# Weight sums of the first ordinary pair on GpSimd, input sums one by one on VectorE

### What is the reference?

```python
def conv_ffn(h, w_up, conv_w, conv_b, w_down):          # first block, h: 1024 x 1024, D_FF = 2816
    a, b = jnp.split(h @ w_up, 2, axis=-1)
    a_pad = jnp.pad(a, ((0, 0), (CONV_W - 1, 0), (0, 0)))
    ac = conv_b + sum(conv_w[i] * a_pad[:, i:i + S] for i in range(CONV_W))
    return (jax.nn.gelu(ac) * b) @ w_down
...
    ffn = (jax.nn.silu(h @ ffn_w_gate[l]) * (h @ ffn_w_up[l])) @ ffn_w_down[l]   # second block
```

### Which lines change?

For pair 1 alone, S1, S2, S4 and the joint low part of S1 and S2 go from VectorE's list to GpSimd's, between the low parts that it makes already. ScalarE makes the high part of S1 and S2 ahead of that of T1 (before: behind T1 and A12). VectorE makes T1 and T3, then T1's low part, and only then T2 and its low part. The sums of later pairs stay where they were.

```diff
             low(A11_B11, part(1, 0, 0), 2)
+            pool_steps = Steps(pool, s["pool_step"])
+            pool.wait_ge(s["raw_in1"], 32)
+            pool_steps.link(nc.gpsimd.tensor_tensor(a_sum[:, S1_T1], part(1, 1, 0), part(1, 1, 1), ALU.add))
+            nc.gpsimd.tensor_tensor(a_sum[:, S2_T2], a_sum[:, S1_T1], part(1, 0, 0), ALU.subtract).then_inc(s["s12_made"], 1)
             low(A12_B21, part(1, 0, 1), 2)
+            pool.wait_ge(s["s12_made"], 1)
+            nc.gpsimd.tensor_tensor(s4[:], part(1, 0, 1), a_sum[:, S2_T2], ALU.subtract).then_inc(s["s4_made"], 1)
+            pool.wait_ge(s["high1"], 1)
+            pool.wait_ge(s["s4_made"], 1)
+            nc.gpsimd.tensor_tensor(a_lo[:, S1_T1:S2_T2 + 1], a_sum[:, S1_T1:S2_T2 + 1], a_hi[:, S1_T1:S2_T2 + 1],
+                                    ALU.subtract).then_inc(s["low1"], 1)
             low(A22_T4, part(1, 1, 1), 2)
...
             high_11(1)
+            high_sums(1)
             high_t(S1_T1, T1, "t1_made")
             high_12(1)
-            high_sums(1)
             high_t(S2_T2, T2, "t2_made")
...
             norm_and_low()
-            make_t1_t3_t2()
-            make_s1_s2_s4(1)
+            make_t1_t3()
             low_t(S1_T1, T1, 1)
-            low_s1_s2(1)
+            make_t2()
             low_t(S2_T2, T2, 2)
```

More of the change, by code:

```diff
@@ L959, in feed_forward @@
              "done0 done1 done2 done3 done4 done5 done6 s1_done u2_done u3_done c11_read c12_read c21_read c22_read "
-             "vector_step conv_done activated g_made gt_step gt_made g_stored0 g_stored1 t_stored "
+             "vector_step pool_step conv_done activated g_made gt_step gt_made g_stored0 g_stored1 t_stored "
              "w_high w_low g_high g_low s_step s_made uses_done bank_done down_read x_back00 x_back01 x_back10 x_back11 "
@@ L1441, in low_t, with make_t1_t3 @@
                 tt(b_lo[:, slot], t, b_hi[:, slot], ALU.subtract).then_inc(s["t_low"], 1)
-            def make_t1_t3_t2():
+            def make_t1_t3():
                 dve.wait_ge(s["b_low_p"], 4)
@@ L1447, in make_t1_t3_t2, with make_t2 @@
                 tt(T3, quarter[1][1], quarter[0][1], ALU.subtract).then_inc(s["t3_made"], 1)
+            def make_t2():
                 dve.wait_ge(s["t1_made"], 1)
```

### What does the profiler show before the change?

One profiled execution on the slowest core, in us unless ns is written; L12 is line 12 of the kernel. 1 busy time (PEld: TensorE's weight loads), 2 busy tenths in 40 slices (PEclk: granted clock), 3 DMA queues, 4 the chain that ended last, 5 costly groups with the idle time before them and its releaser, 6 DMA issues. The chain is left out here.

```text
span 3445.4 us, 55937 instructions
## 1 busy us (share of the span) xinstructions
PE 3249.8 (94%) x22553; PEld 2689.2 (78%) x22553; DVE 2013.1 (58%) x3202; ACT 1170.0 (34%) x1980; POOL 883.6 (26%) x502
## 2 busy tenths in 40 slices
PE   8999999999999989999999889978888989999999
PEld 7878888877787777888888667758786768888887
DVE  5852566622886667777787535243434565555685
ACT  3112222121666223333355410344422053333443
POOL 2332333345310532222100323222221332222000
PEclk9999999999899999999999899989988989999999
DMA  4453334334000641333373274310011423323742
GB/s 128 141 188 121 111 122 123 111 108 154 11 9 29 223 149 59 114 106 102 132 248 116 101 205 111 117 69 22 21 40 63 171 73 108 104 92 115 258 133 97
DMA packets 355294, 387.95 MB, mean 113 GB/s; under 512 B 27328, under 2 KB 258290, under 8 KB 353834
## 3 DMA queue, kind: packets, MB, share of 16 engines
q1 hardware_dynamic: 327518, 303.89, 29.0%
q10 hardware_dynamic: 26560, 78.27, 5.9%
q0 software_dynamic: 960, 2.21, 0.4%
HBM read 271.98 MB, written 112.33 MB: 112 GB/s over the span
## 5 line engine op out<-in xcount | busy, mean ns | idle before, releaser
L1103 PE MATMUL bk<-ffn_bhi,ffn_ahi 128*128 128x512 f32 x1240 | 483.0, 394 | 25.6 <-DVE ffn_blo L1436 8.8
L1103 PE MATMUL bk<-ffn_blo,ffn_ahi 128*128 128x512 f32 x1240 | 482.1, 393 | 0.0
L1103 PE MATMUL bk<-ffn_bhi,ffn_alo 128*128 128x512 f32 x1240 | 481.5, 393 | 0.0
L223 PE MATMUL acc<-h_hi,whi 128*128 128x512 f32 x1136 | 374.0, 408 | 24.1 <-DVE h_lo L2754 6.9
L1069 POOL TENSOR_TENSOR ffn_alo<-ffn_raw,ffn_ahi 128x512 fp32r<-128x512 f32 x134 | 204.1, 1532 | 673.6 <-ACT ffn_ahi L1233 672.7
L223 PE MATMUL acc<-h_lo,whi 128*128 128x512 f32 x1136 | 357.0, 393 | 0.0
L223 PE MATMUL acc<-h_hi,wlo 128*128 128x512 f32 x1136 | 356.1, 393 | 0.0
L206 POOL TENSOR_TENSOR whi<-raw,ones 128x1024 fp32r<-128x1024 f32 (+1 forms) x83 | 158.8, 1913 | 758.1 <-PE acc L223 550.9
L1103 PEld LDWEIGHTS bk<-ffn_bhi,ffn_ahi 128*128 128x128 f32 x1240 | 235.5, 190 | 82.0 <-issue 30.0
L1103 PEld LDWEIGHTS bk<-ffn_bhi,ffn_alo 128*128 128x128 f32 x1240 | 235.8, 190 | 49.8
L1103 PEld LDWEIGHTS bk<-ffn_blo,ffn_ahi 128*128 128x128 f32 x1240 | 235.4, 190 | 48.7
(11 more groups left out here) (604 smaller groups left out, 6519.2 us busy)
## 6 DMA issues: line engine op xcount, KB each, us to landing
ffn_graw<-ffn_gated SPq DMA_DIRECT2D x154, 256.0 KB, 2.7
raw<-w_in SPq DMA_DIRECT2D x51, 512.0 KB, 4.0
projT<-proj_stage ACTq DMA_DIRECT2D x51, 512.0 KB, 3.0
ffn_raw<-w_up SPq DMA_DIRECT2D x44, 512.0 KB, 4.9
ffn_gated<-ffn_gout SPq DMA_DIRECT2D x44, 512.0 KB, 3.2
mix_ada_raw<-w_ada SPq DMA_DIRECT2D x10, 2048.0 KB, 10.3
ffn_gated<-ffn_gt SPq DMA_DIRECT2D x22, 768.0 KB, 6.2
ffn_drow<-w_down SPq DMA_DIRECT2D x44, 256.0 KB, 5.5
```

Source lines behind the costliest of these rows:

```text
L223: last = nc.tensor.matmul(acc[:, t, :], w[:, k, w_cols], x[:, k, t * HALF:(t + 1) * HALF], start=(k == 0 and i == 0), stop=(k == k_tiles - ...
L1103: ins = nc.tensor.matmul(o, wt[:, w, k, :], xt[:, x, k, :], start=first and i == 0, stop=last and i == 2, skip_group_check=reopened)
```

### What were the times without the change?

| | |
|---|---|
| time, median of 3 | 3443.42 us (3442.37 to 3446.66) |
| profiled execution, time and span | 3447.12 us, 3445.4 us |
| TensorE busy | 3249.8 us, 94% |
| VectorE busy | 2013.1 us, 58% |
| ScalarE busy | 1170.0 us, 34% |
| GpSimd busy | 883.6 us, 26% |
| mean granted TensorE clock | 0.961 |

### Did it help?

New time over old: 1.0033, so close to no change.

The changed kernel takes 3458.26 us (median of 8 runs, 3452.49 to 3464.15), the kernel before 3444.77 (median of 8, 3442.37 to 3448.68). The ratio is 1.0033, 95% interval 1.0023 to 1.0043: slower by about 11 us (8 to 15). The forecast was 3455.

A forecast was written before the change was run, and what follows sets the result against it. Preparation by ScalarE, VectorE and GpSimd was taken to set when TensorE starts the first ordinary pair's products. A loss of 6 us in each feed-forward, 12 us in sum, gave 3455 us, range 3446 to 3464.

The forecast's parts named there:

- The direction and the size: Both feed-forwards: slower, 6 us each, 12 us in all, to 3455 us; chance of slower 0.76.
- The path foreseen: Pair 1: VectorE finishes S3's low part some 6 us late, and the T4 and C22 waits pass that to TensorE.
- ScalarE's order delays T1: First feed-forward: the weight sums' high part stands before T1's, which ends at 1300.9 against 1294.1 before; VectorE idles meanwhile.
- The two engines do not overlap: VectorE and GpSimd take turns around the change: T3 took 3.39 us and ended 2.15 us after GpSimd.
- GpSimd's price for the moved work: Three weight sums and their joint low part on GpSimd: 1.2 us for 512 elements, 6.0 us in all.
- What VectorE gives up: Three weight sums and their joint low part leave VectorE: about 2.7 us by its rate in the T3 row.
- the common queue: VectorE and GpSimd, not overlapping, share one queue; the move lengthens it by about 3.3 us.
- TensorE ahead of P2 and P5: Second feed-forward: A12's high part moves to about 2800.5, TensorE stands about 5 us ahead of P2; P5's 2.12 us go.
- Which part is the worse one: ScalarE's order, sums' high part before T1's, called worse than the move's 3.3 us of longer common queue.
- VectorE's late T2: VectorE has T1's low part, T2, a wait for T2's high part and two more low parts ahead of S3's low part.
- Nothing gives it back: After pair 1: nothing later gives back the 12 us, as TensorE sets the pace in the following pairs.

### Why was the prediction right, and where its steps were off?

The loss lies in two stretches, from the start of T1 on VectorE to the start of P3, pair 1's last product, on TensorE: 39.22 and 36.82 us before, 44.57 and 41.67 in the changed kernel, 10.2 us more together. The main cause is that ScalarE makes the high part of the weight sums S1 and S2 ahead of that of T1 and waits for the sums first. VectorE, whose list sets the start of P3 in both stretches, now stands 5.45 and 4.08 us until T1's high part comes, where it did not wait for it before. With only that line put back, the changed kernel's two stretches were 5.3 us longer than before instead of 10.2, and its ratio 1.0019 instead of 1.0033; with that line moved alone in the kernel before, they were 5.4 us longer and the ratio 1.0027. It is half of the loss, and the largest part whose removal was measured. These sizes are read from one trace of each kernel; the intervals of the two ratios, 1.0009 to 1.0029 and 1.0023 to 1.0043, overlap. Putting the sums back on VectorE, with both new orders kept, gave back 2.7 us (7.5 left of 10.2). The parts do not add up: ScalarE's order, the move of the sums and the late T2 alone cost 5.4, 8.2 and 5.6 us.

- **The direction and the size.** The forecast was 12 us, 6 from each feed-forward. The stretches grew by 5.35 and 4.85 us, the time by 0.33%, about 11 us. The path foreseen, VectorE late with S3's low part and through T4's low part TensorE, is the one in the trace: measured from T1, S3's low part ended 5.3 and 5.7 us later than before, where some 6 was foreseen, and T4's low part and P3 started 5.35 and 4.86 later. The 6 us of the second feed-forward were taken over from the first and not worked out; that they came near is in part luck.
- **ScalarE's order delays T1.** Foreseen in the first feed-forward: T1's high part done 11.0 us after T1 began (1300.9 from 1289.9). Measured: 1298.69 - 1287.68 = 11.0. VectorE sat idle for 5.45 us meanwhile.
- **The two engines do not overlap.** That VectorE and GpSimd take turns was foreseen, from T3's 3.39 us. In the changed kernel T3, begun during a GpSimd operation, lasted 3.38 us, and T1, begun ahead of one, 2.29; GpSimd's S1 lasted 3.34 us beside T3 and S2 1.29 us beside an idle VectorE. The Trainium skill, SBUF — State Buffer, "Who interferes with whom", says that a VectorE instruction with two inputs in SBUF contends with a GpSimd instruction that reads SBUF, and that the order of issue decides which of the two blocks. The trace agrees: with the sums moved to GpSimd and both old orders kept, VectorE's operations of 2.28 us lasted 3.36 to 3.39.
- **GpSimd's price for the moved work.** Foreseen 1.2 us for a sum and 6.0 in all. Unblocked, S2 took 1.29 and the joint low part 2.35, so 6.2 with three sums of 1.29. VectorE's sum of the same size took 0.69 us, a factor of 1.9. The Trainium skill, GPSIMD Engine Reference, "3.1 Elementwise — side-by-side cycle accounting", states 1.96 for a float32 addition of 2048 elements, and the rows agree. What VectorE gives up was put too low: foreseen 2.7 us by a rate per element, measured 3.5 (0.68, 0.69, 0.69 and 1.48), so the common queue grows by about 2.7 us and not 3.3.
- **TensorE ahead of P2 and P5.** About 5 us of waiting ahead of P2 was foreseen in the second feed-forward; it was 4.54. That the wait ahead of P5 goes was off: it shrank there from 2.12 to 0.79 us, and a new one of 2.79 us came in the first feed-forward, for the joint low part that GpSimd makes behind S4. In the changed kernel these waits shorten those ahead of P4 (3.11 to 1.73 and 1.02 to 0.23 us); the stretch ends with VectorE.
- **Which part is the worse one.** The prediction called ScalarE's order worse than the move and gave the move 3.3 us of extra queue. Inside the whole change that holds: taken back by itself, the order gave back 4.9 us and the move 2.7. Taken alone it does not: the move with both old orders cost 8.2 us, the order 5.4. The queue's extra length was the wrong measure for the move alone; what counted was which operation stood behind which. With VectorE's list full, the joint low part in the second feed-forward ended late enough to hold TensorE for 4.60 us ahead of P5; ScalarE then waited for P6 and VectorE 7.67 us for T4's high part.
- **VectorE's late T2.** The prediction listed it, with its wait for T2's high part, among the costs of the change. The wait is there (1.98 us in both feed-forwards), but with the sums on GpSimd the late T2 pays: with T2 put back early the changed kernel's stretches lost 13.4 us instead of 10.2 (ratios 1.0047 and 1.0033, whose intervals overlap). Only with the sums on VectorE does it cost: 5.6 us alone, 2.0 beside ScalarE's new order.
- **Nothing gives it back.** The forecast was that nothing behind pair 1 makes up for the loss. The timed loss of 8 to 15 us is compatible with that, as it holds the 10.2 us of the stretches whole. It is not shown more closely: the two profiled spans differ by only 5.5 us, and the time between the two feed-forwards' stretches varies by 10 us from kernel to kernel.

### What carries over to other kernels?

When engines work through fixed lists, look at what stands behind the operation that is moved forward: a 1 us copy that waits for its input holds back everything behind it. Here ScalarE stood 6.8 us ahead of that copy, and the copy of T1 behind it ended 6.8 us later than before. Moving two-input work from VectorE to GpSimd relieved VectorE of little here: of 3.5 us taken off its list, its busy time up to T4's low part fell by 0.8 and 0.3, as others of its operations lasted longer beside GpSimd's, which take 1.29 us where VectorE's take 0.69. And measure the parts of a change together as well as alone: here a reordering that cost 5.6 us of the stretches alone saved 3 us beside the move.

### What was not expected of the hardware?

With both engines supplied, they took turns one operation at a time: with the sums moved to GpSimd and both old orders kept, in the second feed-forward, VectorE's and GpSimd's operations from 2791.5 to about 2806 us alternate, each lasting its own time plus what was left of the other's (VectorE 2.28 + 1.1, GpSimd 1.29 + 2.0). The waiting is inside the durations that the profile gives, not in the idle time before an operation, so a row of 3.3 us where others of its shape take 1.3 or 2.3 is the sign to look for.
